# Expert items of the second block: rows turned on VectorE in pairs of items, empty rows skipped, first small tile prepared inside the item loop, lists made in other places

## The diff under test

- The rows of an item are gathered as four quarter rows for each place, from a second copy of the normed rows in DRAM (`xn_parts`) that GpSimd lays out and SyncE stores. They come to lie so that one transpose of 32 by 32 blocks on VectorE turns them. TensorE turns only the rows of item 0 and of the small tiles.
- A place without a token has an index out of bounds, in the gather, in the store of the results, which is now an indirect one by GpSimd, and in the gather of results for what is in a small tile. Such rows are skipped.
- TensorE makes gate and up of both items of a pair, then down of both, in banks of their own. The first pair stands ahead of the loop; behind it come the gate lists and the turning of the first small tile.
- The token lists are made as soon as the one-hots of each half of the tokens are there.
- Parts of the weights of the first small tile go into other buffers early in the loop, and two lanes of the second small tile are loaded in their place at its end.

```diff
+        tok_less = lists[:, 2 * P + 3 + E2:2 * P + 5 + E2]
...
+        x_blocks = yTf[:, 1024:2048]
+        row_list = trig.rearrange("p a t w -> p (a t w)")[:, 0:WHOLE].bitcast(U32)
+        part_list = rw1.rearrange("p k n -> p (k n)")[:, 0:4 * (WHOLE + 2)].rearrange("p (g i) -> p g i", g=4).bitcast(U32)
...
+        first_half = [kmT_vm[:].rearrange("p a s -> p (a s)"), tmp.rearrange("p t d -> p (t d)")]
...
-        onehot_quad = PRf[:, 2048:2048 + 16 * (QUADS[2] + 1)].rearrange("p (t k i) -> p t k i", t=2, k=8)
+        onehot_quad = kmT_vm[:].rearrange("p a s -> p (a s)")[:, 0:16 * (QUADS[2] + 1)].rearrange("p (t k i) -> p t k i", t=2, k=8)
...
                 pairs = pair_count(sp)
 
                 def load_pair(i, again):
+                    experts = []
                     for s in range(2):
                         k = i * 2 + s
                         if again:
@@ -494,16 +508,22 @@
                             sp.wait_ge(E("moe2_experts_listed"), 1)
                         elif s == 1:
 
+                            load_item_down(0, experts[0])
                             sp.wait_ge(E("moe2_rows_fetched0"), 16)
                             sp.wait_ge(E("moe2_experts_listed"), 1)
-                        e = sp.value_load(item_expert[0:1, bass.ds(k, 1)], min_val=0, max_val=E2 - 1)
-                        sp.dma_start(item_gate_up(s).rearrange("p k n -> p (k n)"), A["w2_pack"][bass.ds(e, 1), :, 0:4096].rearrange("o p n -> p (o n)"))\
+                        experts.append(sp.value_load(item_expert[0:1, bass.ds(k, 1)], min_val=0, max_val=E2 - 1))
+                        sp.dma_start(item_gate_up(s).rearrange("p k n -> p (k n)"), A["w2_pack"][bass.ds(experts[s], 1), :, 0:4096].rearrange("o p n -> p (o n)"))\
                             .then_inc(E(f"moe2_gate_up_loaded{s}"), 16)
+                    for s in range(2):
                         if again:
 
-                            sp.wait_ge(E("moe2_down_made"), k)
-                        sp.dma_start(item_down(s).rearrange("p k f n -> p (k f n)"), A["w2_pack"][bass.ds(e, 1), :, 4096:6144].rearrange("o p n -> p (o n)"))\
-                            .then_inc(E(f"moe2_down_loaded{s}"), 16)
+                            sp.wait_ge(E("moe2_down_made"), i * 2 + s)
+                        if again or s == 1:
+                            load_item_down(s, experts[s])
+
+                def load_item_down(s, e):
+                    sp.dma_start(item_down(s).rearrange("p k f n -> p (k f n)"), A["w2_pack"][bass.ds(e, 1), :, 4096:6144].rearrange("o p n -> p (o n)"))\
+                        .then_inc(E(f"moe2_down_loaded{s}"), 16)
 
                 load_pair(0, False)
                 sp.wait_ge(E("bank_filled"), last_use("shdown"))
@@ -515,9 +535,20 @@
 
                         for half in (1, 0):
                             load_down(2, half, j, e)
-                with sp.Fori(1, pairs) as i:
+                load_pair(1, True)
+                sp.wait_ge(E("bank_filled"), group_at["gates2"][2])
+                sp.wait_ge(E("moe2_experts_listed"), 1)
+                sp.wait_ge(E("xn_parts_stored"), 16)
+                sp.wait_ge(E("moe2_experts_listed"), 1)
+                for j in range(2):
+                    e = sp.value_load(item_base[0:1, j:j + 1], min_val=0, max_val=E2 - 1)
+                    load_first_half(j, first_half[j], e)
+                with sp.Fori(2, pairs) as i:
                     load_pair(i, True)
                 return pairs
...
+            def load_first_half(j, dst, e):
+                sp.dma_start(dst, A["w2_pack"][bass.ds(e, 1), :, 2048:4096].rearrange("o p n -> p (o n)")).then_inc(E("moe2_first_half_loaded"), 16)
...
 
-                experts = quad_experts(0)
-                lane_after("moe2_gate_up_made", pairs * 2, 1, 0, experts)
-                load_lane(2, 1, 1, experts[1])
-                lane_after("moe2_down_made", pairs * 2, 2, 0, experts)
-                lane_after("moe2_gate_up_made", pairs * 2 + 1, 1, 2, experts)
-                load_lane(2, 1, 3, experts[3])
-                lane_after("moe2_down_made", pairs * 2 + 1, 2, 1, experts)
-                with sp.Fori(1, quads_n) as i:
-                    sp.wait_ge(E("moe2_experts_listed"), 1)
-                    experts = quad_experts(i)
+                first, second = quad_experts(0), quad_experts(1)
+                lane_after("moe2_gate_up_made", pairs * 2, 1, 0, second)
+                load_lane(2, 1, 1, second[1])
+                sp.wait_ge(E("moe2_gate_up_made"), pairs * 2 + 1)
+                for j in (2, 3):
+                    load_first_half(j, quad_w[:, 1, j, :], first[j])
+                lane_after("moe2_down_made", pairs * 2, 2, 0, first)
+                lane_after("moe2_down_made", pairs * 2 + 1, 2, 1, first)
+
+                def load_quad(i, experts, lanes):
                     for g, freed in enumerate(("moe2_quad_gate_up_half", "moe2_quad_gate_up_made")):
                         sp.wait_ge(E(freed), i)
-                        for j, e in enumerate(experts):
-                            load_lane(2, g, j, e)
+                        for j in lanes[g]:
+                            load_lane(2, g, j, experts[j])
                     sp.wait_ge(E("moe2_quad_down_made"), i)
                     for half in (1, 0):
                         for j, e in enumerate(experts):
                             load_down(2, half, j, e)
+
+                load_quad(1, second, (range(4), (2, 3)))
+                with sp.Fori(2, quads_n) as i:
+                    sp.wait_ge(E("moe2_experts_listed"), 1)
+                    load_quad(i, quad_experts(i), (range(4), range(4)))
...
+            sp.wait_ge(E("xn_parted"), 2)
+            sp.dma_start(xn_parts_dram.rearrange("(t p a) n -> p t a n", p=P, a=4), xn_parts.rearrange("p t a k w -> p t a (k w)")).then_inc(E("xn_parts_stored"), 16)
...
                 pairs = pair_count(pool)
                 pool.wait_ge(E("xn_stored2"), 16)
 
-                def gather(k, slot, taken, count):
-                    pool.tensor_copy(token_now[:, slot:slot + 1], token_list[:, bass.ds(k, 1)]).then_inc(E(f"moe2_{taken}"), 1)
-
-                    pool.wait_ge(E("moe2_listed"), 1)
-                    pool.wait_ge(E(f"moe2_{taken}"), count)
-                    pool.indirect_dma_start(xg[:, slot, :], None, xn_dram[2],
-                                            bass.IndirectOffsetOnAxis(ap=token_now[:, slot:slot + 1], axis=0))\
-                        .then_inc(E(f"moe2_rows_fetched{slot}"), 16)
-
-                gather(0, 0, "first_tokens_taken", 1)
-                with pool.Fori(1, pairs + 1) as i:
+                pool.tensor_copy(token_now[:, 0:1], token_list[:, 0:1]).then_inc(E("moe2_first_tokens_taken"), 1)
+                pool.wait_ge(E("moe2_listed"), 1)
+                pool.wait_ge(E("moe2_first_tokens_taken"), 1)
+                pool.indirect_dma_start(xg[:, 0, :], None, xn_dram[2], bass.IndirectOffsetOnAxis(ap=token_now[:, 0:1], axis=0), bounds_check=S - 1, oob_is_err=False)\
+                    .then_inc(E("moe2_rows_fetched0"), 16)
+
+                pool.wait_ge(E("moe2_parts_listed"), 1)
+                pool.wait_ge(E("xn_parts_stored"), 16)
+
+                def gather_parts(k, slot, count):
+                    pool.tensor_copy(part_now[:, slot, :], part_list[:, :, bass.ds(k, 1)].rearrange("p a o -> p (a o)")).then_inc(E(f"moe2_parts_taken{slot}"), 1)
+
+                    pool.wait_ge(E("moe2_parts_listed"), 1)
+                    pool.wait_ge(E(f"moe2_parts_taken{slot}"), count)
+                    pool.sem_inc(E("moe2_gathers_opened"), 1)
+                    for g in range(4):
+                        pool.indirect_dma_start(xg[:, slot, 256 * g:256 * (g + 1)], None, xn_parts_dram,
+                                                bass.IndirectOffsetOnAxis(ap=part_now[:, slot, g:g + 1], axis=0), bounds_check=4 * S - 1, oob_is_err=False)\
+                            .then_inc(E(f"moe2_rows_fetched{slot}"), 16)
+
+                def store(j, slot, copied_, count):
+                    pool.wait_ge(E("moe2_result_copied"), copied_)
+                    pool.sem_inc(E("moe2_stores_opened"), 1)
+                    pool.tensor_copy(row_now[:, slot:slot + 1], row_list[:, bass.ds(j, 1)]).then_inc(E(f"moe2_result_rows{slot}"), 1)
+
+                    pool.wait_ge(E("moe2_parts_listed"), 1)
+                    pool.wait_ge(E(f"moe2_result_rows{slot}"), count)
+                    pool.sem_inc(E("moe2_stores_opened"), 1)
+                    pool.indirect_dma_start(y_dram, bass.IndirectOffsetOnAxis(ap=row_now[:, slot:slot + 1], axis=0), ysb[:, slot, :], None,
+                                            bounds_check=WHOLE * P - 1, oob_is_err=False).then_inc(E(f"moe2_result_stored{slot}"), 16)
+
+                gather_parts(1, 1, 1)
+                pool.wait_ge(E("y_filled"), 16 * 8)
+                pool.wait_ge(E("moe2_rows_turned"), 2)
+                gather_parts(2, 0, 1)
```

(213 more changed lines are left out.)

31 lines of the change are left out of this document (18 added, 13 removed).

## The program it belongs to

```python
def moe_ffn(h, w_router, e_bias, w_eg, w_eu, w_ed, w_sg, w_su, w_sd):
    t = h.reshape(-1, D)
    scores = jax.nn.sigmoid((t @ w_router).astype(jnp.float32))
    sel = scores + e_bias.astype(jnp.float32)
    ...  # the 4 best of 8 groups, then the TOP_K = 8 best experts of a token
    w = jnp.take_along_axis(scores, eidx, axis=-1)
    w = w / jnp.sum(w, axis=-1, keepdims=True) * ROUTED_SCALE
    gates = jnp.sum(jax.nn.one_hot(eidx, N_EXPERTS, dtype=jnp.float32) * w[..., None], axis=-2)

    def expert_chunk(args):
        xc, gch = args
        hg = jnp.einsum('cd,edf->cef', xc, w_eg)
        hu = jnp.einsum('cd,edf->cef', xc, w_eu)
        a = jax.nn.silu(hg) * hu * gch[..., None]
        return jnp.einsum('cef,efd->cd', a, w_ed)

    routed = lax.map(expert_chunk, (tc, gc)).reshape(T, D)
    shared = (jax.nn.silu(t @ w_sg) * (t @ w_su)) @ w_sd
    return (routed + shared).reshape(B, S, D)
```

## The kernel as it stood

| what | value |
|---|---|
| time, median of 3 | 1228.33 us (1224.95 to 1228.72) |
| profiled execution: its time, its span | 1225.82 us, 1224.0 us |
| busy share of the span: PE, DVE, ACT, POOL | 84%, 32%, 17%, 7% |
| chain of work that ended last | PE 66%, DMA 23%, DVE 5%, ACT 2% |
| HBM read, written | 347.05 MB, 49.19 MB |

### Its profile

One profiled execution on the slowest core, in us unless ns is written; L12 is line 12 of the kernel. 1 busy time (PEld: TensorE's weight loads), 2 busy tenths in 40 slices (PEclk: granted clock), 3 DMA queues, 4 the chain that ended last, 5 costly groups with the idle time before them and its releaser, 6 DMA issues.

```text
span 1224.0 us, 13832 instructions
## 1 busy us (share of the span) xinstructions
PE 1025.9 (84%) x5115; PEld 553.9 (45%) x5115; DVE 392.9 (32%) x887; ACT 204.5 (17%) x439; POOL 79.7 (7%) x129
## 2 busy tenths in 40 slices
PE   7999997876776666699999998899999999665566
PEld 3545543332221111245555444778787887321111
DVE  1795213143010000234914126322323223244412
ACT  2204202230111111202624021111111111000000
POOL 0000001101000000000000000110101001122000
PEclk9999998987898888899999997899999999977888
DMA  8551577898999999952598958799999999899996
GB/s 301 206 206 69 215 267 307 315 396 326 379 407 417 417 418 417 404 142 95 204 354 315 366 210 358 274 391 357 355 357 357 354 360 356 314 416 417 417 416 282
DMA packets 78509, 395.76 MB, mean 323 GB/s; under 512 B 17503, under 2 KB 19787, under 8 KB 53195
## 3 DMA queue, kind: packets, MB, share of 16 engines
q1 hardware_dynamic: 63803, 329.59, 69.5%
q0 software_dynamic: 11504, 54.19, 12.0%
q10 hardware_dynamic: 3168, 11.54, 2.3%
HBM read 347.05 MB, written 49.19 MB: 324 GB/s over the span
## 4 chain that ended last, share of the span: by engine, by line
PE 66%; DMA 23%; DVE 5%; ACT 2%; SPq 2%; issue 2%; DVEq 0%; POOL 0%; POOLq 0%
PE bank L805 29%; DMA wring<-in_w_pack 21%; PE bank L1047 13%; PE bank L1058 6%; PE bank L979 6%; PE bank L816 3%; PE bank L1083 2%; SPq L480 2%; PE bank L1001 1%; PE bank L870 1%; PE bank L1010 1%; DMA wring<-in_pack_z.0 1%; PE bank L837 1%; DVE PRT L2107 1%; ACT PRT L1420 1%
## 5 line engine op out<-in xcount | busy, mean ns | idle before, releaser
L805 PE MATMUL bank<-wring,hT 128*128 128x512 f32 (+3 forms) x608 | 251.6, 575 | 5.9 <-DVEq L1616 3.8
L979 PE MATMUL bank<-wring,kT 128*32 128x512 f32 x784 | 128.6, 809 | 86.1 <-DMA wring<-in_w_pack 82.0
L805 PEld LDWEIGHTS bank<-wring,hT 128*128 128x128 f32 x608 | 114.6, 201 | 133.9 <-issue 124.0
L1047 PEld LDWEIGHTS bank<-qT,wring 128*128 128x128 f32 x1408 | 164.2, 196 | 16.4 <-issue 12.7
L1047 PE MATMUL bank<-qT,wring 128*128 128x128 f32 x1408 | 164.7, 279 | 5.7 <-DMA wring<-in_w_pack 2.9
L979 PEld LDWEIGHTS bank<-wring,kT 128*32 128x32 f32 x784 | 29.8, 142 | 179.4 <-DMA wring<-in_w_pack 97.4
L1058 PE MATMUL bank<-wring,PRT 128*128 128x512 f32 x176 | 81.4, 606 | 1.3
L2107 DVE TENSOR_TENSOR PRT<-bank,PRT 128x256 f32<-128x256 f32 x22 | 9.3, 425 | 197.0 <-ACT PRT L1420 197.0
L805 PE MATMUL bank<-wring,yT 128*128 128x512 f32 x160 | 71.0, 597 | 0.7 <-ACT yT L1345 0.7
L1010 PE MATMUL bank<-yT 128*128 128x512 f32 x104 | 53.4, 637 | 19.6 <-ACT yT L1436 5.7
L1001 PE MATMUL bank<-wring,kiT 128*32 128x512 f32 x416 | 54.8, 649 | 10.8 <-ACT kiT L1431 5.7
(11 more groups left out here) (356 smaller groups left out, 982.2 us busy)
## 6 DMA issues: line engine op xcount, KB each, us to landing
wring<-in_w_pack SPq DMA_DIRECT2D x120, 1024.0 KB, 17.2
wring<-in_w_pack SPq DMA_DIRECT2D x104, 512.0 KB, 18.6
wring<-in_w_pack SPq DMA_DIRECT2D x22, 2048.0 KB, 9.0
y_dram<-gateB SPq DMA_DIRECT2D x8, 4096.0 KB, 19.5
wring<-in_w_ada POOLq DMA_DIRECT2D x24, 1024.0 KB, 7.3
y_dram<-PRT ACTq DMA_DIRECT2D x22, 512.0 KB, 9.1
wring<-in_pack_z.0 SPq DMA_DIRECT2D x1, 2048.0 KB, 10.8
wring<-in_pack_z.2 SPq DMA_DIRECT2D x1, 2048.0 KB, 18.7
```

Source lines behind the costliest of these rows:

```text
L805: mm = nc.tensor.matmul(b[:, 0:n], lhs(k, t), w[:, k, c0:c0 + n], start=(k == 0), stop=(k == nk - 1))
L979: mm = nc.tensor.matmul(bank[lane[j], 0, :], xqT[:, k, lane[j]], w[:, (k % 4) * 512:(k % 4 + 1) * 512], start=(k == 0), stop=(k == KD - 1))
L1047: mm = nc.tensor.matmul(bank[:, 2, f * P:(f + 1) * P], item_gate_up(s)[:, k, f * P:(f + 1) * P], xT[:, s, k, :], start=(k == 0), stop=(k = ...
```

## Expected

TensorE was taken to limit the item loop and the transfers the part behind it. The terms summed to 34 to 36 us less, with 4 taken off for late weights: 1197 us, range 1183 to 1216.

## Timing with the edit

Faster: a run takes 3.6% less time than it did.

| | before | after |
|---|---|---|
| time, median | 1228.37 us (1224.95 to 1228.72) | 1182.9 us (1181.55 to 1184.56) |
| ratio | | 0.9636, 95% interval 0.9615 to 0.9658 |
| span of the profiled execution | 1224.0 us | 1182.7 us |
| busy share PE, DVE, ACT, POOL | 84%, 32%, 17%, 7% | 84%, 35%, 17%, 15% |

A forecast was written before the change was run, and what follows sets the result against it.

The forecast's parts named there:

- late weights: Whole sum: 4 us taken off the gain for weights that come late now that both limits lie close together.
- Step 1: Item loop: turning leaves TensorE, 10.7 us an item remain, TensorE stays the limit; 22 times 1.1, 24 us less.
- Step 2: Item loop: about 60% of places filled, gathers and stores cost 1.7 us instead of 2.9, transfers 10.1 us an item.
- Step 3: End of the item loop: preparation of the first small tile goes inside the loop, about 4 us less.
- Step 4: Behind the loop: two megabytes of weights asked for earlier, 5 us less at 415 GB/s.
- Step 5: Behind the loop: a fifth of the sixteen gathers of results, 1.6 us each, is skipped, another 5 us less.
- Step 6: Ahead of the first item: lists in halves give 2 us, second copy and longer lists cost 4 to 6; gate lists stay on TensorE.
- The rival: Item loop: quarter-row gathers cost by the packet, an item takes 13.0 us, kernel near 1245 us; slower had chance 0.06.

## Afterwards

### Why the prediction came near, and where its steps went wrong

The forecast was 1197 us (1183 to 1216), 31 us less; measured were 1182.9 us, 45 us less, 0.1 us below the low end of the range. The direction was right, the gain was put a third too small, the largest step had its reason wrong, and the terms for late weights, early weights and skipped results missed what the runs showed.

**The main cause.** The item loop is limited by TensorE, and the change makes a pair of items 2.4 us shorter (23.55 to 21.16 us), 26 us over 11 pairs and so the largest part of the 45. Nearly all of it needs two edits together: the turning on VectorE and the order in pairs. In the kernel before, TensorE had work of 1.1 us, the turning of the next rows, just where it would otherwise have waited 0.9 us for ScalarE (0.38 us) and VectorE (0.42 us) to make the hidden values. With the changed kernel set back to one item at a time, the turning still on VectorE, an item took 11.8 us as before and the kernel 1207.1 us; with turnings put into that gap it took the same 11.8 us and 1208.0 us. With the pairs kept and the turning put back on TensorE, a pair took 22.9 us and the kernel 1198.9 us, so the order by itself gives 0.64 us a pair, 7 us. So the turning is worth about 16 us (19 in the steady loop, less a wait that it hides), and only in pairs, where the gate products of the second item fill the wait of the first. The pairing is worth 24 us on top of the turning on VectorE, and without it that turning is worth nothing. The other 17 us of the gain are there without it too (1207.1 us against 1224.6 of the kernel before in the same measurement): in its trace they are mainly 10.6 us behind the loop and 3.8 between the loop and the small tiles.

**Step 1, TensorE leaves 10.7 us an item once it no longer turns (24 us).** The size was nearly right (10.58 us an item, 26 us), the reason was not. The prediction subtracted the turning from an engine without gaps and did not ask what would stand in its place. The chain of waits of the kernel before had the answer: at every item it goes from the gate products over ScalarE and VectorE to the down products, and does not name the turning. The prediction never said that the order in pairs is what makes the time free. By the chain, 1.84 of the 2.4 us a pair are the two waits of 0.92 us, and 0.53 are the down products: 16 of them in a row take 6.87 us, eight by themselves 3.70. The Trainium skill, "TensorE: Matmul & The Clock Gate", section "Step-by-step: what each phase is for", says that in a stream of products the filling of one hides the draining of the one before, and that a single one can't hide its drain; the trace agrees in direction, with 0.26 us less for each group of eight, but no run shows that this is the cause.

**Step 2, skipped places cut the transfers to 10.1 us an item.** They take 10.1 us. But the loop did not need it: with no place skipped the software queue moved 14.68 MB and not 9.40 over seven pairs, and these took the same 148.12 us. The places skipped in items, their stores and the small tiles are together worth 6 us of the profiled execution and 7 of the median (1190.1 us without them), and 4.6 of these lie behind the loop.

**Step 3, the first small tile's preparation, 4 us.** The gap between the last item and the first small tile went from 5.0 to 1.2 us, 3.8 us less. Right; its turning now costs 0.9 us behind the first pair, which is counted in step 6.

**Step 4, two megabytes of weights asked for earlier, 5 us.** Behind the loop it is 5.0 us, as forecast. In the loop the same bytes lie in the queue ahead of the third pair's weights, and TensorE loses 4.5 us: it waits 2.55 us for them, and then its 128 gate products take 16.19 and not 14.29 us, at a granted clock of 0.59 in the first 3.7 us and 0.95 in the next 4. With those loads put back as before, the kernel took 1183.8 us against 1182.9: no gain. The step failed by counting what the bytes free and not what they delay; the 4 us that the prediction took off "for weights that come late" have the size of this loss, but their reason was another, that both limits of the loop lie close together. In the steady loop no wait for weights appeared, even with the queues at 100.3%; that the size fits is luck, and as the kernel before lost as much elsewhere, nothing should have been taken off.

**Step 5, a fifth of the result rows skipped, 5 us.** With every result row fetched, the part behind the loop was 2.7 us longer in the profiled execution and the kernel 1.2 us by the medians, which is not clear of zero. The share was guessed twice too large: 0.8 of 8.4 MB were skipped, 9% and not a fifth. What the sum left out is that the small tiles' own gathers and the last stores skip places too: with no place skipped in the lists that part was 4.6 us longer. The three effects (5.0, 2.7 and 4.6) add to 12.3 us, and the part behind the loop is 12.1 us shorter. Part of this agreement is chance: in bytes the three are 2.1, 0.8 and 2.0 MB, and only 3.9 MB less went through. This step and the last had forecast 10.

**Step 6, 2 to 4 us lost ahead of the first item and the gate lists only moved.** The first item began 3.2 us earlier, 0.9 of which had come before the lists. The gate lists and the turning of the first small tile then cost 4.4 us behind the first pair (806.22 to 810.62), so both together lost 2.1 us. The net is what was forecast; no run took this part by itself, so what the lists in halves gave and what the second copy cost is not shown.

**The rival, gathers that cost by the packet (1245 us),** is refuted twice: the software queue counts 335 packets an item for the quarter rows and the stores, where gathers and stores had 286, so the packets hardly grew, and with full tiles it took 25.5% of 148.12 us over 14 items, 2.7 us an item, where whole rows took 2.9 for both.

Why the total was missed by 14 us: 4 were the discount for late weights. The changed kernel does lose 4.5 us that way, but the kernel before lost as much at its third item (a wait of 2.86 us and then gate products of 8.88 us where 7.16 are usual), so the difference is nothing; in all the kernel before lost 7.1 us at its first items beyond its steady 11.78 an item, and the changed one 6.9 beyond its pairs and the lists. Without the early weights it lost 2.3, so it is the early weights that gave this gain away. Of the rest, 2.3 us were the pairs, 2.1 the part behind the loop, 1 the loss around the first items, 0.9 lay further ahead, and about 4 lie between the medians (45 us apart) and the profiled executions (41 us apart). The kernel before had medians of 1225.2 and 1224.6 us beside the later runs, so part of these 4 is the scatter of its time.

### What to carry to other kernels

Work on a full engine is not always on the path: a wait of the same length can lie beneath it. Before subtracting it, follow the chain of waits over it: if the chain goes from the instruction before it over other engines to the one behind it, taking the work away leaves a wait of nearly the same length, and what frees the time is an order in which independent work stands there, here the next item's gate products. The weights asked for earlier here went into a stretch where the DMA engines were already nearly full (shares of 0.96 to 0.99 in the kernel before) and were paid for there, 4.5 us against 5.0 gained, so both ends have to be timed before such a move is counted as a gain.

### What the runs showed of the hardware that was not expected

- Skipped rows do not lower the count of packets. Over seven pairs the queues counted 8718 packets with places skipped and 8718 without; only the bytes changed, 53.36 and 58.59 MB, and 2830 packets instead of 1560 were under 512 B. The software queue's share went from 25.5% to 17.1%: 36% fewer bytes for 33% less time.
- Transfers with shares that add to 100.3% of the sixteen engines did not lengthen the loop by a hundredth of a microsecond. The weights' own share fell from 78.2 to 74.8% for the same bytes, so a share is not a fixed price that can be added up.
- One transpose of 128 by 1024 on VectorE took 1.24 us beside 1.04 us for eight turnings on TensorE. The Trainium skill, "VectorE: DVE Perf Modes", section "The three transpose paths", says that VectorE turns blocks of 32 by 32 only and can't turn 128 by 128 as one; in this kernel the gather of quarter rows puts the blocks in their places, and GpSimd, which issues these gathers and now the stores too, was busy for 15% of the span and not 7%. It never stood in the chain of waits of the steady loop (857 to 1027 us).
- A wait of TensorE cost more than its length. Behind 2.55 us without work the granted clock was 0.59 for 3.7 us and 0.95 for the next 4, and 128 gate products took 16.19 and not 14.29 us; in the kernel before, behind a wait of 2.86 us, it was 0.53 for 3.2 us, and 64 of them took 8.88 and not 7.16 us.
